# One transfer for the activations instead of two halves, at the start of an eight-core decoder block

### Which function is being tuned?

```python
def rmsnorm(x, g):
    r = lax.rsqrt(jnp.mean(x * x, axis=-1, keepdims=True) + EPS)
    return x * r * g

h = rmsnorm(x, g_mix)                          # x: (1, 1024, 1024)
proj = einsum('bsd,de->bse', h, w_in)          # pu, pv, q, k, v, gate_a, gate_b
y_a = spatial_gating(gelu(pu), gelu(pv), g_sgu, w_s, b_s)
y_b = swa_sink_attention(q, k, v, sinks, rel_bias)
x = x + (sigmoid(gate_a) * (y_a @ w_pa) + sigmoid(gate_b) * (y_b @ w_pb)) @ w_out
h2 = rmsnorm(x, g_ffn)
x = x + (silu(gate) * val) @ w_down            # gate, val = conv(h2 @ w_up)
return rmsnorm(x, g_final)
```

### Which lines change?

`XPARTS` goes from 2 to 1, so that `XK` becomes 8. All of x is read by one transfer, the first on the queue; ScalarE squares it in one instruction, and VectorE's eight products that make `h` and ScalarE's square wait for the whole.

```diff
-XPARTS = 2
+XPARTS = 1
 XK = KD // XPARTS
...
-            sp.dma_start(xt[:, 0:XK, :], x[:, 0:XK, :]).then_inc(s_x[0], 16)
+            sp.dma_start(xt[:, :, :], x).then_inc(s_x[0], 16)
             sp.dma_start(rb[0:NBUCKET, :], rel_bias).then_inc(s_rb, 16)
             sp.dma_start(brow[0:NBUCKET + 1, :], bucket_rows).then_inc(s_rb, 16)
-            sp.dma_start(xt[:, XK:KD, :], x[:, XK:KD, :]).then_inc(s_x[1], 16)
             for c in range(5):
                 load(c)
...
             square_x(0)
-            square_x(1)
```

### What does the profiler show before the change?

The page is one execution under the profiler, slowest core; times in us unless marked ns, Lnnn a source line. Parts: engine busy times, 40 slices in busy tenths (PEclk is TensorE's granted clock), DMA queues, the critical chain, the costliest instruction groups (busy, mean ns, idle before and its releaser), DMA issues.

```text
span 256.4 us, 4222 instructions; the slowest of 8 cores (254.7 to 256.4 us)
## 1 busy us (share of the span) xinstructions
PE 244.6 (95%) x1708; PEld 230.1 (90%) x1708; DVE 109.5 (43%) x285; ACT 80.9 (32%) x178; POOL 4.4 (2%) x14
## 2 busy tenths in 40 slices
PE   8489999999999999999999999999999999999991
PEld 8268987999897999999999999999999999999970
DVE  1472440248910113313416482643618163772853
ACT  3401400623523000001007344250606324560642
POOL 1001000100000000000010000000000000000000
PEclk9869989988999988988889888888988888889997
DMA  6999999999777486879785867887878788760002
GB/s 165 301 337 325 339 233 223 394 346 340 239 235 249 173 248 252 282 266 285 268 284 178 271 234 271 309 273 284 273 245 303 270 266 279 276 224 0 0 1 82
DMA packets 10569, 62.96 MB, mean 246 GB/s; under 512 B 1152, under 2 KB 2741, under 8 KB 3382
## 3 DMA queue, kind: packets, MB, share of 16 engines
q1 hardware_dynamic: 10252, 62.43, 73.4%
q10 hardware_dynamic: 298, 0.27, 0.4%
HBM read 61.78 MB, written 0.92 MB: 245 GB/s over the span
## 4 chain that ended last, share of the span: by engine, by line
PE 90%; DMA 4%; DVE 2%; ACT 1%; issue 1%; SPq 1%; ACTq 0%; DVEq 0%
PE ps L894 70%; DMA raw<-in_weights 4%; PE aux L876 4%; PE aux L878 4%; PE aux L877 4%; PE ps L876 2%; PE ps L877 2%; PE ps L878 2%; PE aux L967 1%; PE aux L986 1%; PE aux L976 1%; PE ps L1000 1%; PE aux L1076 0%; DVE w_lo L601 0%; DVE conv L809 0%
## 5 line engine op out<-in xcount | busy, mean ns | idle before, releaser
L894 PE MATMUL ps<-h,raw 128*128 128x130 f32 (+1 forms) x544 | 72.1, 295 | 4.8 <-DMA raw<-in_weights 4.8
L894 PEld LDWEIGHTS ps<-h2r,raw 128*128 128x128 f32 x576 | 75.9, 216 | 0.7
L894 PE MATMUL ps<-h2r,raw 128*128 128x130 f32 x576 | 76.0, 301 | 0.0
L894 PEld LDWEIGHTS ps<-h,raw 128*128 128x128 f32 x544 | 68.4, 201 | 7.0 <-DMA raw<-in_weights 5.0
L450 ACT ACTIVATE w_hi<-raw 128x1024 fp32r<-128x1024 f32 x26 | 27.0, 1052 | 54.6 <-DMA raw<-in_weights 45.1
L601 DVE TENSOR_TENSOR w_lo<-raw,w_hi 128x1024 fp32r<-128x1024 f32 x26 | 31.5, 1218 | 0.0
L823 DVE TENSOR_TENSOR conv<-conv 128x128 f32<-128x128 f32 x22 | 6.4, 292 | 51.0 <-ACT conv L562 50.0
L809 DVE SCALAR_TENSOR_TENSOR conv<-ps,par,conv 128x128 f32<-128x128 f32 x72 | 20.1, 342 | 0.0
L876 PE MATMUL aux<-w_hi,f_lo 128*128 128x512 f32 x44 | 19.2, 437 | 0.4 <-DVE f_lo L827 0.4
L877 PE MATMUL aux<-w_lo,f_hi 128*128 128x512 f32 x44 | 18.3, 417 | 0.0
L878 PE MATMUL aux<-w_hi,f_hi 128*128 128x512 f32 x44 | 18.3, 417 | 0.0
(11 more groups left out here) (144 smaller groups left out, 191.0 us busy)
## 6 DMA issues: line engine op xcount, KB each, us to landing
raw<-in_weights SPq DMA_DIRECT2D x56, 1024.0 KB, 6.7
xt<-in_x SPq DMA_DIRECT2D x2, 516.0 KB, 6.0
band<-band_rows SPq DMA_DIRECT2D x4, 256.0 KB
gfin<-in_g_final SPq DMA_DIRECT2D x1, 512.0 KB, 8.7
band_rows<-rrow SPq DMA_DIRECT2D x1, 384.0 KB
out_dram<-outbuf SPq DMA_DIRECT2D x1, 352.0 KB, 2.8
wsT<-in_w_s SPq DMA_DIRECT2D x1, 256.0 KB, 21.4
out_dram<-outbuf ACTq DMA_DIRECT2D x1, 160.0 KB, 2.7
```

The lines of the kernel that those rows point to most:

```text
L894: mm = pe.matmul(dst, w_tile(u, at0 + k), acts[:, k, cols], start=k == 0, stop=k == kn - 1)
```

### What were the times without the change?

| | us |
|---|---|
| median of three runs | 258.57 (258.09 to 259.0) |
| the profiled execution's own time | 258.15 |
| span of its slowest core (core 6) | 256.4 |
| TensorE matmul busy | 244.6 (95%) |
| VectorE busy | 109.5 (43%) |
| ScalarE busy | 80.9 (32%) |
| DMA queue of SyncE, share of 16 engines | 73.4% |
| the two transfers of x, issue to landing | 4.4 and 7.7 |

### What did the forecast say?

The prediction took TensorE's wait for weight transfer 0, and so the k projection's start, to bound the kernel. Saving 0 to 0.4 us gave 258.57 - 0.2 = about 258.4 us, between 257.5 and 259.4.

### What happened to the run time?

About level: a run takes 0.49% less time than it did.

Over twelve runs of each, the changed kernel took 257.41 us (256.12 to 258.79) where the kernel before took 258.55 us (257.42 to 259.79). The ratio is 0.9951 with a 95% interval of 0.9929 to 0.9973, so the change saves about 1.3 us. The forecast was 258.4 us, between 257.5 and 259.4. Ratios and mean spans leave out the executions in which the cores of one die ran longer at a lower granted clock.

A forecast was written before the change was run, and what follows sets the result against it.

The forecast's parts named there:

- What bounds the kernel there: First 14 us: weight transfer 0, not x, ends TensorE's idle 4.80 us; the end moves with the k projection's start.
- Off the path: Landing and reduction of x: whole x at 8 to 10 us, reduction by 16.0 at worst, 3.5 us of slack remain.
- On the path: Queue ahead of weight transfer 0: one issue of 0.35 us fewer, same bytes, full queue; 0 to 0.4 us less.
- The issue that went away: Ahead of the weights' issue: one DMA issue of 0.35 us disappears, counting at most partly because the queue is full.
- The strongest way to a slower end: DMA queue: long rows handled worse or engines further apart, weight transfer 0 lands 1 us later, kernel takes 259.6 us.
- The low clock: Around TensorE's wait for the weights: granted clock of 0.62 and 0.67 stays, since the wait stays.

### Why was the prediction wrong?

The forecast was 258.4 us, no change; the kernel became 1.3 us faster (257.41 against 258.55 us, ratio 0.9951, 0.9929 to 0.9973).

**The main cause.** Before the change, two small tables (1 KB and 49.5 KB) stood in the DMA queue between the halves of x. They set the 16 shares in which a transfer lands apart, and weight transfer 0, two places behind, inherited that: its last share came 3.7 us after its first (mean of eight cores), and TensorE has to wait for the last. With x read as one transfer the tables stand behind it and the gap is 2.2 to 2.4 us. The k projection started at 12.14 us instead of 13.30, and the rest of the kernel moved with it (the second projection at 18.18 instead of 19.58, the scores at 42.96 instead of 44.35); of these 1.40 us, 1.16 are the earlier start and 0.25 a shorter k projection. The number that shows the cause: with the two halves kept and only the tables moved behind them, the k projection started at 12.38 us and the mean span of the cores fell by 0.99 +- 0.12 us, of 1.48 +- 0.17 for the whole change on another chip. With the second half also issued 0.7 us later than that, it still fell by 0.89 +- 0.16.

**What bounds the kernel there: right.** The forecast said that weight transfer 0, not x, ends TensorE's wait of 4.80 us, and that the end moves by what the k projection moves. In the traces the k projection starts 1.16 us earlier, and the time is 1.3 us shorter.

**Off the path: right.** The whole of x was expected at 8 to 10 us and came at 8.67 on the slowest core. The reduction of the squares was allowed to slip to 16.0 us and ended at 14.90; TensorE wanted it at 18.30.

**On the path: the step that failed.** The forecast said: "The bytes ahead of weight transfer 0 are the same and the queue is full, so the issue counts at most partly", and made the sum 0 to 0.4 us. Both premises hold (the same bytes, DMA share 0.98 to 1.04 in both), but the conclusion took the queue for one pipe. Full on average says when the average share lands: that moved by 0.38 us, from 11.09 to 10.71. The wait ends with the last of 16, which moved by 1.16 us, from 13.26 to 12.10. The missed 0.8 us is the gap that closed. The forecast had seen that no table would stand ahead of the second part of x any more, but used it for the landing of x alone, and it counted engines running apart only as a danger of the new kernel, not as what the kernel before already had. The trace of before could have warned: by its packet records 3.4 MB had started to move by 14.0 us, when 2.3 MB would have been enough for x, the tables, the parameters and weight transfer 0. The other 1.1 MB was later weights, whose first shares land before the last ones of weight transfer 0. When weight transfer 0 had landed, 3.20 MB had started before the change and 2.93 MB after it (means of eight cores); at the 316 to 344 GB/s of the trace the 0.27 MB fewer are worth 0.8 us, an estimate, and about the missed part.

**The issue that went away: worth nothing that shows.** The forecast gave it 0.4 us at most. The changed kernel issues the weights at 2.18 us (mean of eight cores), the kernel before at 2.57. With one transfer whose rows were cut to 4128 bytes they were issued at 2.67 us, since that transfer took longer to issue, and the k projection still started at 12.39; with two transfers and the tables behind, issued at 3.28, at 12.38; and with the second half issued late as well, at 3.44, at 12.00. Whether the earlier issue adds a few tenths to the changed kernel, no run separates.

**Rows of 8256 bytes: the feared side didn't come.** The strongest way to a slower end was that long rows are handled worse or that the engines run further apart. They went as 128 undivided packets and the shares came closer. Long rows are worth a little if anything: 12.14 and 12.16 us with them against 12.39 with short ones in one transfer, and -1.48 +- 0.17 against -1.07 +- 0.20 us of span, on two chips, and the short ones also had the weights issued 0.5 us later. That x is squared and scaled as a whole gave -0.28 +- 0.10 us by itself.

**The low clock: half right.** The forecast kept the wait and with it the low clock before and in the k projection. In the k projection the clock stayed low, 0.72 on the slowest core after 0.67. Before it, it did not: 0.95 after 0.62 on the slowest cores, where TensorE now worked up to 11.22 us and had before been idle since 9.22. Its wait for the weights fell to 0 to 2 us from 2.7 to 4.8, by more than the start moved, because the small matmuls that read the tables now run about 1 us later. The forecast hadn't looked at who waits for the tables. The k projection took 5.64 us after 5.89 in the mean of eight cores. That is at most a small part of the gain, and as single cores differ by over 1 us, it isn't shown that the shorter wait is its reason.

**What stays open.** Why small transfers between the halves set the shares apart. That the 33 rows of the larger table go to only 11 of 16 shares is not the reason: with 48 rows on all 16 the gap was 3.78 us and the span unchanged (+0.04 +- 0.19). With the 1 KB table alone between the halves the span gained only 0.25 +- 0.12 us. Nor does it happen on every core: with both tables between the halves, and only the work on x made to wait for the whole, two of eight cores had gaps of 1.64 and 1.86 us. With the tables ahead of the whole of x the gap was narrow (2.21 us), but the span fell by 0.56 +- 0.16 only; how much of the gain of the order is the gap and how much the time at which TensorE gets the tables is not separated. And one case doesn't fit: with the halves taken by partitions and both tables between them, the gap was 0.70 us and the span fell by 0.94 +- 0.17.

### What carries over to other kernels?

A transfer that something waits for ends with its slowest share, so in a full queue look at how far apart the shares land, not only at the bytes ahead. Keep small loads that are not urgent behind the large ones that open the work, and not between the parts of one: here that alone was worth 1.0 us of the cores' mean span, though the slowest core's time did not show it beyond its interval (ratio 0.9980, 0.9957 to 1.0003). Then look who waits for the small loads: on one core here they came just in time. When a change at the start moves little, average over all cores and executions, since one core's start varies by 1 us or more.

### What did the runs show of the hardware?

- The 16 shares of one transfer of 1 MB landed up to 5.0 us apart (one core with the tables between the halves, the larger of 48 rows: 9.35 to 14.35 us) and as close as 0.40 us (one core with the halves taken by partitions: 10.78 to 11.18 us) while the queue was full in both.
- A gap once opened is carried on: with the tables between the halves it was 1.7 us for the first half of x, 3.1 for the second, 3.7 for weight transfer 0 and 3.5 for weight transfer 1.
- With the tables behind the halves and the weights issued 0.9 us later than in the kernel before (3.44 against 2.57 us, means of eight cores), the first share of weight transfer 0 came at 10.05 against 9.55 us, but the last at 11.96 against 13.26.
- Rows of 8256 bytes were moved as single packets with a median of 312 ns on core 0, and rows of 4128 bytes in 160 ns, so by the byte the medians are alike. Read as two transfers of 64 partitions, the same rows of 8256 bytes had medians of 0.53 to 0.63 us by core.
- A transfer of 33 rows posted 11 increments as it landed, and one of 48 rows 16.
